# Hybrid decoder layer on eight cores: another order of the attention's units, of the gate's evacuations and of the last tile

**Profiler page.** How to read it: one execution, slowest core, us unless ns; L and a number is a source line. 1 busy time by engine, 2 the same in 40 slices (tenths; PEclk the granted TensorE clock), 3 DMA queues, 4 the chain that set the end, 5 groups by cost and what they waited for, 6 DMA issues and landing times.

```text
span 558.7 us, 10091 instructions; the slowest of 8 cores (552.5 to 558.7 us)
## 1 busy us (share of the span) xinstructions
PE 450.9 (81%) x3613; PEld 232.0 (42%) x3613; DVE 272.3 (49%) x600; ACT 384.4 (69%) x489; POOL 231.5 (41%) x208
## 2 busy tenths in 40 slices
PE   1468777689587999996587686797989989898985
PEld 0123333244244465442253443454545455454552
DVE  0366667997737001433513437425465453556523
ACT  2276869579168326997488376586878979788880
POOL 3124655366349850000307306236153644445451
PEclk9987979899698999999588699798999989899999
DMA  6897800001803401122900012122112112222023
GB/s 159 145 268 147 225 0 1 2 2 12 138 9 67 96 1 39 39 67 60 231 3 1 2 39 71 45 76 77 60 41 92 65 51 76 77 73 81 19 96 114
DMA packets 11373, 40.04 MB, mean 72 GB/s; under 512 B 1942, under 2 KB 2326, under 8 KB 10398
## 3 DMA queue, kind: packets, MB, share of 16 engines
q1 hardware_dynamic: 8414, 29.05, 16.2%
q0 software_dynamic: 2912, 10.34, 11.4%
...
## 4 chain that ended last, share of the span: by engine, by line
PE 56%; DVE 21%; ACT 10%; issue 7%; DMA 3%; POOL 2%; DVEq 0%; SPq 0%; ACTq 0%; POOLq 0%
PE ps L618 16%; PE ps L716 9%; PE ps L769 8%; PE ps L735 8%; PE ps L613 4%; ACT A L863 4%; PE ps L714 4%; DVE catT L897 3%; DVE A L965 3%; DVE A L873 2%; DMA A<-w_in 2%; DMA A<-xg 2%; DVE catT L1003 1%; DVE A L915 1%; DVE catT L906 1%
## 5 line engine op out<-in xcount | busy, mean ns | idle before, releaser
L863 ACT ACTIVATE A<-ps 128x1024 bf16<-128x1024 f32 (+1 forms) x222 | 213.9, 1031 | 66.5 <-PE ps L716 40.8
L618 PE MATMUL ps<-A 128*128 128x512 bf16 x512 | 122.7, 395 | 24.2 <-DVE catT L897 10.6
L735 PEld LDWEIGHTS ps<-vtok,A 128*128 128x128 bf16 x1648 | 75.2, 102 | 58.8 <-issue 31.1
L716 PE MATMUL ps<-A 128*128 128x512 bf16 x272 | 85.7, 398 | 9.3 <-DVE A L991 7.2
L735 PE MATMUL ps<-vtok,A 128*128 128x65 bf16 x1648 | 81.2, 199 | 11.8 <-DVE A L965 7.9
L618 PEld LDWEIGHTS ps<-A 128*128 128x128 bf16 x512 | 50.6, 100 | 90.3 <-issue 35.9
L1068 POOL TENSOR_SCALAR_AFFINE_SELECT A<-A 128x1024 bf16<-128x1024 bf16 x44 | 47.6, 1091 | 87.1 <-ACT A L863 87.0
L958 DVE TENSOR_SCALAR small<-ps 128x8 f32<-128x8 f32 x48 | 7.9, 164 | 113.9 <-PE ps L735 99.3
L769 PE MATMUL ps<-A,catT 128*128 128x512 bf16 x128 | 42.5, 394 | 5.7 <-DVE catT L1003 5.6
L714 PE MATMUL ps<-A 68*128 68x512 bf16 x140 | 45.4, 412 | 1.7 <-ACT A L863 1.4
L769 PE MATMUL ps<-A 128*128 128x512 bf16 x128 | 40.7, 379 | 0.0
...
## 6 DMA issues: line engine op xcount, KB each, us to landing
...
```

Of the source, the lines that this page charges most:

```text
L618: mm = pe.matmul(bank, wv[:, kc, off:off + 128], xb[kc][:, tgs(tg)], start=(kc == 0), stop=(kc == 7))
L716: mm = pe.matmul(o, Kt[g][:, kt * 128:(kt + 1) * 128], Qg[g][:, qc], start=True, stop=True)
L735: mm = pe.matmul(OB[:, g * 512 + j * 65:g * 512 + (j + 1) * 65], P[:, c0:c0 + 128], vtok_v[:, 0 if u["kind"] == "s" else 1, u["kt"], g, :] ...
L863: act.activation(PT[u["idx"] % N_PT][ks, :], SB[u["idx"] % 2][ks, :], AF.Exp, scale=0.125)._wait_ge(*p_s.to(u["idx"] + 1)).then_inc(a_e.se ...
```

**Old kernel.**

| | us |
|---|---|
| median of 3 runs (560.0 to 577.19) | 563.15 |
| the profiled execution | 559.84 |
| its span on the slowest core, core 4 | 558.7 |
| first part, until the last NR's end | 264 |
| attention, until the last E's end | 280 |
| what follows it | 15 |

**Task.**

```
h = rms_norm(x); proj = h @ w_in                 # 2048 x 1024 @ 1024 x 2840
lru_x, lru_z, q, k_c, v_c, k_s, v_s, k_w, v_w, nsa_z, gates = split(proj)
lru = rg_lru(conv4(lru_x)) * silu(lru_z)         # a = exp(-8 r softplus), h = a h + sqrt(1-a^2) i x
kc = rms_norm(mlp(blocks of 32 of k_c)); vc = mlp(blocks of v_c)       # 127 compressed keys
p_c = softmax(q kc); o_c = p_c vc                # branch c, over compressed keys
sel = the 8 best blocks of 64 keys by p_c        # per query and group
o_s = attention over the selected blocks         # branch s
o_w = attention over the last 512 keys           # branch w
nsa = (g0 o_c + g1 o_s + g2 o_w) * silu(nsa_z)
y = x + [lru * silu(lru_z), nsa] @ w_out
```

**Change tried.** On the program as a whole: DVE keeps two of KC's four copies, the other two go to ACT, behind the group's last LN and ahead of SI. W 1 gets a buffer of its own (the half of the x staging that is done by then) and is issued in group 2; W 2 stands ahead of the ZM. On ACT and POOL the ZS and ZM of groups 0 to 2 stand ahead of the decay of group 3. In the attention, group c of a tile runs two tiles ahead, a group's masked units come first, ST and TR stand at least three slots apart, and the first S waits for 22 normalized jobs only. At the end, ADD 1 and 2 of the last tile go from POOL to DVE, TR follows sooner, each half of its output gets a bank of its own (PS[0], PS[1], then free), and the first four products of each half stand ahead of TR's use.

```diff
@@ scalar_order
         o += [("LN", 2, p), ("LN", 3, p)]
+        if tg > 1:
+            o += [("KC", kv, t_) for t_ in (2 * tg - 4, 2 * tg - 3) for kv in (0, 1)]
         o += [("SI", c, tg) for c in range(4)]
-    o += [("TZ", i) for i in range(12, 16)]
+    o += [("TZ", i) for i in range(12, 16)] + [("ZS", c, tg) for tg in range(3) for c in range(4)]
     o += [("EA", c, 3) for c in range(4)] + [("LN", c, 3) for c in range(4)] + [("SG",)]
-    o += [("ZS", c, tg) for tg in range(4) for c in range(4)] + [("C1",), ("C2",)]
+    o += [("ZS", c, 3) for c in range(4)] + [("C1",), ("C2",)]
@@ gpsimd_order
+            if tg == 2 and c == 0:
+                o.append(("W", 1))
...
-    o.append(("W", 1))
-    o += [("A2", c, 3) for c in range(4)] + [("U", c, 3) for c in range(4)] + [("W", 2)]
-    o += [("ZM", c, tg) for tg in range(4) for c in range(4)]
+    o += [("W", 2)] + [("ZM", c, tg) for tg in range(3) for c in range(4)]
+    o += [("A2", c, 3) for c in range(4)] + [("U", c, 3) for c in range(4)]
+    o += [("ZM", c, 3) for c in range(4)]
@@ attn_units
-    seq = [("c", 0), ("c", 1), ("w", 0), ("s", 0)]
+    seq = [("c", 0), ("w", 0), ("c", 1), ("s", 0), ("c", 2)]
     for r in range(1, 16):
         seq.append(("w", r))
-        if r + 1 < 16:
-            seq.append(("c", r + 1))
+        if r + 2 < 16:
+            seq.append(("c", r + 2))
         seq.append(("s", r))
...
-            mine = [dict(kt=kt, mask="diag" if kt == i else None) for kt in range(i + 1)]
+            mine = [dict(kt=kt, mask="diag" if kt == i else None) for kt in [i] + list(range(i))]
@@ attn_slots
+            if item[0] in ("ST", "TR"):
+                if t < mb_from:
+                    at(mb_from, item)
+                    continue
+                mb_from = t + 3
...
-            if not held and s_n - pv_n <= LAG:
+            if not held and s_n - pv_n <= (LAG if pv["grp"] > 1 else 2):
...
+                if p == 15 and pv["kind"] == "s":
+                    fill += [("OM", p, h, kc) for h in range(2) for kc in range(4)]
...
-                    at(t + 7, ("TR", p))
-                    at(t + 9, ("OMS", p))
+                    at(t + (7 if p < 15 else 3), ("TR", p))
+                    at(t + (9 if p < 15 else 3), ("OMS", p))
@@ build
-        wst = [A3[:, k * 2048:(k + 1) * 2048].bitcast(BF16) for k in range(3)] + [TB[:, :]]
+        wst = [A3[:, k * 2048:(k + 1) * 2048].bitcast(BF16) for k in range(3)] + [TB[:, :], A1[:, 2048:4096].bitcast(BF16)]
-        WBUF = {0: (0, 1), 3: (1, 1), 4: (2, 1), 5: (3, 1), 1: (0, 2), 2: (2, 2)}
+        WBUF = {0: (0, 1), 3: (1, 1), 4: (2, 1), 5: (3, 1), 1: (4, 1), 2: (2, 2)}
...
+        def om_bank(pos, h):
+            return PP if pos < 15 else PS[h]
@@ tensor_program
-            pe.wait_ge(*v_nm.to(24))
+            pe.wait_ge(*v_nm.to(22))
...
+                    if u["idx"] == 1:
+                        pe.wait_ge(*v_nm.to(24))
...
-                    pe.wait_ge(*g_ad.to(ad_at[(pos, 2)]))
+                    pe.wait_ge(*(g_ad.to(ad_at[(pos, 2)]) if pos < 15 else v_la.to(2)))
...
-                        else:
-                            pe.wait_ge(*v_oe.to(om_n))
+                        elif pos < 15:
+                            pe.wait_ge(*v_oe.to(om_n))
+                        else:
+                            pe.wait_ge(*a_e.to(n_units))
@@ scalar_program
+                elif o[0] == "KC":
+                    act.wait_ge(*v_xb.to(24))
+                    act.wait_ge(*p_pj.to(n))
+                    src = PS[(n - 1) % 4][HI, :].rearrange("p (n s l) -> p l s n", s=8, l=2)
+                    for l in range(2):
+                        act.activation(KB2[kv][1][l * 64:(l + 1) * 64, :, tg * 32:(tg + 1) * 32], src[:, l], AF.Copy).then_inc(a_kc2.sem, 1)
@@ vector_program
+                elif s[0] == "ADD" and s[1] == 15 and s[2] > 0:
...
+                        dve.tensor_tensor(T, T, t_of(15, "w"), ALU.add)._wait_ge(*v_ob.to(ev_of[(15, "s")])).then_inc(v_la.sem, 1)
...
+                        dve.tensor_tensor(cattm[1], T, siluz[:, i * 512:(i + 1) * 512], ALU.mult)._wait_ge(*v_la.to(1)).then_inc(v_la.sem, 1)
@@ gpsimd_program
-                        pool.wait_ge(*p_pj.to(pj_at[("x", 3, 3)]))
+                        pool.wait_ge(*v_xb.to(24))
```

More of the change, by code:

```diff
@@ L234, in attn_units @@
         elif kind == "w":
-            mine = [dict(kt=kt, mask="atri" if kt == i - 4 else "diag" if kt == i else None) for kt in range(max(0, i - 4), i + 1)]
+            mine = [dict(kt=kt, mask="atri" if kt == i - 4 else "diag" if kt == i else None) for kt in [i] + list(range(max(0, i - 4), i))]
         else:
-            mine = [dict(kt=kt, mask="diag" if kt == i else None) for kt in range(i + 1)]
+            mine = [dict(kt=kt, mask="diag" if kt == i else None) for kt in [i] + list(range(i))]
         grp += 1
@@ L473, in build @@
         d_x = [[sig("d_x%d%d" % (k, h), 16) for h in range(4)] for k in range(2)]
-        d_w = [sig("d_w%d" % b, 16) for b in range(4)]
+        d_w = [sig("d_w%d" % b, 16) for b in range(5)]
         d_w1 = sig("d_wcmp", 32)
@@ L514, in build @@
         v_kc2 = sig("v_kc2")
+        a_kc2 = sig("a_kc2")
         p_bp = sig("p_bp")
@@ L545, in build @@
         g_ad = sig("g_ad")
+        v_la = sig("v_la")
         p_tr = sig("p_tr")
@@ L558, in build @@
         tr_at = {s[1]: k + 1 for k, s in enumerate([s for s in aslots if s[0] == "TR"])}
-        ad_at = {s[1:]: k + 1 for k, s in enumerate([s for s in aslots if s[0] == "ADD"])}
+        ad_at = {s[1:]: k + 1 for k, s in enumerate([s for s in aslots if s[0] == "ADD" and (s[1] < 15 or s[2] == 0)])}
         oe_at = {s[1:]: k + 1 for k, s in enumerate([s for s in aslots if s[0] == "OE"])}
         BRANCH = {"c": 0, "s": 1, "w": 2}
+        def om_bank(pos, h):
+            return PP if pos < 15 else PS[h]
         def t_of(pos, kind):
@@ L768, in tensor_program @@
                         lhs = catn[pos % 3][:, (kc - 4) * 128:(kc - 3) * 128]
-                    mm = pe.matmul(PP, lhs, w_outb[:, kc, h * 512:(h + 1) * 512], start=(kc == 0), stop=(kc == 7))
+                    mm = pe.matmul(om_bank(pos, h), lhs, w_outb[:, kc, h * 512:(h + 1) * 512], start=(kc == 0), stop=(kc == 7))
                     if kc == 7:
@@ L1068, in gpsimd_program @@
                         pool.affine_select(v, v, [[0, 8], [sg, 128]], ALU.is_ge, 0.0, base=b0, channel_multiplier=-sg).then_inc(g_mk.sem, 1)
-                elif s[0] == "ADD":
+                elif s[0] == "ADD" and (s[1] < 15 or s[2] == 0):
                     pos, k = s[1:]
```

26 lines of the change are left out of this document (17 added, 9 removed).

**Forecast.** No engine was taken as the bound throughout: PE is nearly gapless from lru_z to the last normalized job, and in the attention PE and ACT wait around short tiles. 559.84 - 5.9 - 6.7 - 8.1 - 2.2 = 537.0 us, range 526 to 551.

**Effect.** The kernel now needs 3.9% less time.

The changed kernel takes 540.29 us (median of 6 runs, 536.09 to 549.46); beside it the kernel before took 562.05 (560.0 to 587.53). The ratio is 0.9607, 95% interval 0.9561 to 0.9652: faster. The comparisons leave disturbed runs out, so a ratio can differ a little from that of the medians. The profiled execution is 536.09, so 23.75 under the one of before; the forecast was 22.9 under it.

A forecast was written before the change was run, and what follows sets the result against it.

The forecast's parts named there:

- first part: Up to the normalized jobs: earlier lru_z jobs and split KC copies were to save 5.9 us.
- start: Start of the attention: the first S of branch s was to come 6.7 us sooner (bounds 3.1 and 8.0).
- middle: Attention's middle: fewer waits of ST and S, less new waits for OB, plus some clock; 8.1 us saved (bounds 0 and 18).
- end: Last tile: no mask wait (1.2) and own banks with earlier products (1.0); 2.2 us saved (bounds 0.5 and 3.2).
- The 3.06 us of waiting for the DMA and the 1.8 us of clock behind it: lru_z jobs: the wait for their weights goes, and the stretch behind it no longer starts at 1.2 GHz; both counted as gained.
- There are 2.5 us to spare, so I cost it at 0: Decay of group 3 behind the twelve ZS: its ZS at 204, bank wanted near 206.5, so the delay costs nothing.
- the copies of KC, put at -1.0: Groups 2 and 3: moving half the copies from DVE to ACT saves net 1.0 us (between -1.8 and +0.7).
- 3 x 2.1 = 6.3: Attention's middle: new waits for v_ob at three short groups (w and s of position 1, s of position 3), 2.1 us each.
- DVE's waits for OB: Rival in the middle: NV, TK and NV queue on DVE, waits grow by 8.1 us; 545.0 us, chance 0.17; sign: above 14 us.
- Masks: Slower rival: each w and s group's first PV waits 1.2 us for POOL's mask; 573 us, chance 0.04.
- The clock's mark: Sign of the rival that the clock swings at new pauses: 0.6 to 0.7 behind positions 0 and 2; 542.4 us, chance 0.10.
- The first part's mark: Sign of the rival that the gain ahead of the attention is given back: PE waits for L867; 542.9 us, chance 0.10.

The follow-up runs named there:

- no_kc: Changed kernel with all four copies of the compressed keys (KC) back on DVE; 535.23 us, one run.
- decay_first: Changed kernel with all ZS and ZM behind the decay of group 3 again; 535.98 us, one run.
- y_first: Changed kernel with KC's copies split in group 3 only, and group 3's EA and A2 ahead of the twelve ZS and ZM; 534.07 us, ratio to before 0.9525.
- first_only: Kernel before with only the edits ahead of the attention (KC split, W 1 early, twelve ZS and ZM ahead of the decay); 561.76 us, ratio 1.002.
- attn_only: Changed kernel with everything ahead of the attention as before, so only the attention and its end are changed; 539.2 us, ratio to before 0.9622.
- y_tk: Changed kernel with TK two and ST three slots later behind each compressed group from position 1 on; 535.5 us, ratio to before 0.9464.
- c_one: Changed kernel with each compressed group only one query tile ahead again; 545.98 us, ratio to before 0.9745.
- mask_last: Changed kernel with the masked unit last within a group again; 540.72 us, ratio to before 0.9631.

**Why the prediction was right, and where it was not.**

The time came out where it was put (537.0; 536.09 in the profile, 540.29 as median, inside the range), the sign and the places were right, but the terms were off in both directions. Measured as medians of the eight cores, first part, start, middle, end: -2.9, -8.0, -11.1, -2.3, together -24.3; the prediction had -5.9, -6.7, -8.1, -2.2, together -22.9. That the sum fits so well is luck: 3.0 us too much in the first part stand against 3.0 too little in the middle and 1.3 at the start.

- **First part: the step that failed.** Three terms. The 3.06 us of waiting for the DMA and the 1.8 us of clock behind it were read on the slowest core. Cores 1, 2 and 4 of the kernel before waited 2.0 to 3.1 us, and their granted clock in the lru_z jobs was 0.90 to 0.94 (z 29.5 to 30.7); the other five waited 1.0 to 1.4 and had 1.00 (z 27.8 to 28.2). This line is core 5, where the wait is 1.03:

```profile
171.00 1.24 PE L618 MATMUL ps<-A 128*128 128x512 bf16 x5 [1.03 <-DMA A<-w_in]
```

  no_kc puts the buffer at 1.3 in the median core, and z went from 28.1 to 27.8, 0.3 instead of 1.8. Second, "There are 2.5 us to spare, so I cost it at 0" asked only when the first ZS behind the decay frees its bank. That came as worked out (34 us behind the first lru_z matmul; 206.16 against 172.53). What was late were C1 and C2, behind the fourth ZS: 1.1 us, shown by decay_first and y_first, which both take it away. Third, the copies of KC, put at -1.0, gave 0.5 to 3.2 in the median core and nothing on the two slowest ones. There the wait and the clock did come back (z 29.5 to 27.8), but with the pause of 3.10 and the late C1 the slowest core gained 2.8 us up to the last NR (209.3 to 206.5, from the first lru_x matmul of group 1), not 5.9.
- **What the first part was worth at the end.** The prediction carried it through to the end of the kernel unchanged. Alone it is worth nothing (first_only), as the late attention lost 3 us to the clock on seven of eight cores; with the new attention it is not told from nothing (0.9607 and 0.9622). Corrected it is: y_first has 0.9525, and its interval (to 0.9541) does not reach that of attn_only (from 0.9601).
- **Start: right, a little small.** -8.0, the far end of its bounds: the other matmuls ran while the selection was copied, so S of s starts 0.3 us behind the copy (269.35 to 269.68), where 0.9 was counted, and the chain from NV to the selection took 3.57 instead of 4.19. attn_only has the same 8.0 with the first part of before.
- **Middle: right in mechanism, small in size.** Of the 12.4 us of waits 10.9 went (9.2 to 1.5 for ST, 3.2 to none for S). The "3 x 2.1 = 6.3" given back for OB were 2.9 (10.4 to 13.3): the new pauses are there, but of 0.8 to 1.1 us, and one of 1.9. That leaves, by subtraction, some 3 us of the 11.1 for the clock and smaller waits; 2.0 was counted. The granted clock rose from 0.86 to 0.88 in stage A and from 0.94 to 0.97 in B. Left out of the sum were ST's 4.1 us of waits for the selection itself; they stayed, and y_tk took them away. c_one shows that all 8.0 of stage A hang on the second tile of lead. The rule of the Trainium skill that the prediction weighed (TensorE: Matmul & The Clock Gate, "A second HAM failure mode: psum-queue depth-cycling") agrees with the trace behind position 0, where the clock stayed at 0.57, and hardly behind position 2 (0.86).
- **End: right.** Its two parts show in mask_last: 1.2 for the mask, 1.1 for the banks and the earlier products.
- **The rivals.** DVE's waits for OB, 13.3, stay under the 14 set as the mark. Masks cost 1.5 us in all. The clock's mark, 0.6 to 0.7 behind positions 0 and 2, was met at the first (0.57) and not at the second (0.86). The first part's mark, PE waiting for L867 at the first normalized jobs, was not met; it waited for L873.
